# Dense gate and up products in the two-block kernel: one 512-column product for both parts of the tokens, halves added afterwards

## The chip, the cores and the metric

The kernel runs on one core of a Trainium2 chip. The metric is the device time of one launch in microseconds (us); below it is the time of that core from its first to its last instruction where a profile is meant, and the median of timed runs where a time is meant.

## What is computed

The reference runs two blocks of a language model, each of two layers, on 256 tokens of width 1024 in float32: a hybrid attention layer, a dense feed-forward, a state-space layer and a mixture of experts, and then two layers of a second block. The change touches the dense feed-forward of the first block alone:

```
D_MODEL = 1024
SEQ = 256
FFN_DENSE = ((8 * D_MODEL // 3 + 127) // 128) * 128      # 2816

def swiglu(h, w_gu, w_down):
    g, u = jnp.split(h @ w_gu, 2, axis=-1)
    return (jax.nn.silu(g) * u) @ w_down
```

Here `h` is the modulated, normalised hidden state (256 x 1024), `w_gu` is 1024 x 5632 (gate columns, then up columns) and `w_down` is 2816 x 1024.

## The kernel before

**Products in parts.** Every float32 operand of a product is split into an upper part that TensorE takes at its fast rate (`fp32r`) and a lower part, the rest. A product is three matmuls into one sum: upper by upper, upper by lower, lower by upper. Weights come from HBM into `slots`; ScalarE copies a unit's upper part into `uh_dense_w` (`Units.split_hi`, L141), VectorE subtracts it from the raw weights into `ul_dense_w` (`Units.split_lo`, L147). These two buffers hold three units each (`NUNIT`, `depth`), so the upper part of unit n waits until TensorE has used unit n - 3.

**The stage.** `dense` makes 22 units of 256 weight columns by 1024 rows for gate and up, a gate unit (even number) and then the up unit of the same columns, and 11 units for `w_down` behind them. A unit gives two tiles (f = 0, 1) of 128 weight columns by 256 tokens. For each tile `Units.columns` walks the 8 blocks k of 128 rows, with the weights as the stationary operand and the tokens as the moving one: upper weights by upper tokens `hT`, upper weights by lower tokens `hTl_`, lower weights by `hT`, 256 columns each: 24 matmuls for a tile, 44 tiles. Each tile takes the next of the 8 PSUM banks (512 float32 columns), of which it fills 256. The two token tiles `hT` and `hTl_` stand in the trace as `HT` and `HTl`.

**What follows a pair.** When a gate unit and its up unit are done (m odd, i = m - 1 + f), ScalarE writes the silu of the gate tile to `sg`, VectorE multiplies `sg` by the up tile (event `gated`), ScalarE copies the upper part to `hTh` (`split_h_scalar`), VectorE subtracts the lower part into `hTl` (`split_h_vector`). There are two `sg` buffers, so the silu of i waits for `hTl` of i - 2.

**What sets the order.** Nothing is reordered: each engine runs its list as written. ScalarE's loop does, for each n, the upper part of unit n and then the tail of pair m = n - 2 if m is odd. VectorE's loop does the lower part of unit n, and then for f = 0, 1 one step of a side job and the tail of the pair. The side job (`side_vector`, `side_gpsimd`, `side_tensor`) makes the modulation vectors of later layers: GpSimd's queue loads 512 KB pieces into three rotating buffers (`beside` twice, `gate`), VectorE multiplies each by a row and sums it (L158, about 1.2 us), six steps in seven calls. At the end of a job the sums `gcol` go through TensorE (L134, `k_ident,gcol`); in the dense stage the last of these stands in TensorE's list ahead of the last 36 matmuls of the down product. After the dense stage the next layer begins with the sums X.

**Names in the rows.** L134 is a matmul, L141 an activation, L147 a tensor_tensor, L158 the side job's product and sum, L182 a DMA start. `uh`/`ul` are upper and lower weights.

Of the kernel before, what the change touches and what calls it, by code (L numbers as in the profile page):

```python
# [7 lines left out]
R32 = mybir.dt.float32r  # L8
AF = mybir.ActivationFunctionType
# [3 lines left out]
T = 256  # L13
KC = 8
# [324 lines left out]
class Units:  # L339
# [63 lines left out]
    def columns(self, e, n, hT, hTl, o, c0=0, w=128, ready=None, idle=0):  # L403

        hi, lo = self.parts(e, n)
        idle_products(self.S.c, e, o[:, 0:128], idle)
        for k in range(KC):
            if ready:
                e.wait_ge(*ready(k))
            x, y = hi[:, k, c0:c0 + w], lo[:, k, c0:c0 + w]  # L410
            e.matmul(o, x, hT[:, k, :], k == 0, False)
            e.matmul(o, x, hTl[:, k, :], False, False)
            m = e.matmul(o, y, hT[:, k, :], False, k == KC - 1)
        return m

    def rows(self, e, n, hT, hTl, o, h):

# [147 lines left out]
def idle_products(c, e, o, n):  # L565

    for _ in range(n):
        e.matmul(o, c.K["ident"][:, 0:o.shape[0]], c.K["ident"][:, :])
# [1417 lines left out]
def dense(c):  # L1986
# [2 lines left out]
    before = c.hyb  # L1989
    S = c.dense = Stage(c, "dense")  # L1990
    v, a, t, g = S.v, S.a, S.t, S.g
    hT, hTl_ = c.put(24.5, "HT1", [128, KC, T], R32), c.put(32.5, "HTl1", [128, KC, T], R32)
    sg = [c.put(40.5 + i, f"sg{i}", [128, T]) for i in range(2)]
    hTh, hTl = c.put(42.5, "hTh", [128, 22, T], R32), c.put(64.5, "hTl", [128, 22, T], R32)
    units = pair_units("dense", FF)
# [1 line left out]
    U = Units(S, "w", units + down_units("dense", 22), 2048, buffers=[c.put(at, f"u{n}_dense_w", [128, 3, 2048], R32) for n, at in (("h", 86.5), ("l", 110.5))])  # L1997
# [11 lines left out]
    def tensor(e):  # L2009
        c.side_t.until(("dense", ("cols", 0)), ("dense", ("cols", 1)))  # L2010
        turn_tensor(c, e, S, xn, [v.at(("xn", 0)), v.at(("xn", 1))], (6, 5))
        c.side_t.pace = (6, 7)
        for n in range(NU):
            for f in range(2):
                c.side_t.step()
                ps = c.banks.take(("dense", n, f))
                e.wait_ge(*ps.was)
                U.columns(e, n, hT, hTl_, ps.t[:, 0:256], f * 128, ready=lambda k: v.at(("HT", 4 + k // 2)), idle=0 if n or f else 6).then_inc(*t.up(("tile", n, f)))
            U.used(n)
        project_tensor(c, e, S, U, hTh, hTl, NU, [[2 * k, 2 * k + 1] for k in range(11)], lambda k: v.at(("hTl", k)))  # L2020
        c.side_t.until(("dense", "rows"))
        S.t.mark("end")
# [9 lines left out]
    def scalar(e):  # L2032
        e.wait_ge(*before.v.at("attention_end"))
        for n in range(EARLY):
            U.split_hi(e, n)
        norm_scalar(c, e, S, [before.v.at(("X", h)) for h in range(2)])
        before.wait_for(e, "end")
        modulated_scalar(c, e, S, "dense", hT, 0)
        modulated_scalar(c, e, S, "dense", hT, 1)
        for n in range(AHEAD, len(U) + AHEAD):  # L2040
            if EARLY <= n < len(U):
                U.split_hi(e, n)
            m = n - AHEAD
            if 0 <= m < NU and m % 2:
                for f in range(2):
                    i = m - 1 + f
                    ps = c.psum.of(("dense", m - 1, f))
                    e.wait_ge(*t.at(("tile", m - 1, f)))
                    if i > 1:
                        e.wait_ge(*v.at(("hTl", i - 2)))  # L2050
                    else:
                        e.wait_ge(*v.at(("HT", 7)))
                    e.activation(sg[i % 2][:, :], ps.t[:, 0:256], AF.Silu).then_inc(*a.up(("silu", i)))
                    c.psum.leave(("dense", m - 1, f), a)
                    if i:
                        split_h_scalar(e, i - 1)
            if m == NU:
                split_h_scalar(e, 21)
        S.a.mark("end")
# [5 lines left out]
    def vector(e):  # L2065
# [10 lines left out]
        for n in range(AHEAD, len(U) + AHEAD):  # L2076
            if EARLY <= n < len(U):
                U.split_lo(e, n)
            m = n - AHEAD
            if 0 <= m < NU:  # L2080
                for f in range(2):
                    c.side_v.step()
                    if m % 2 == 0:
                        continue
                    i = m - 1 + f
                    ps = c.psum.of(("dense", m, f))
                    e.wait_ge(*t.at(("tile", m, f)))
                    e.wait_ge(*a.at(("silu", i)))
                    e.tensor_tensor(sg[i % 2][:, :], sg[i % 2][:, :], ps.t[:, 0:256], ALU.mult).then_inc(*v.up(("gated", i)))
                    c.psum.leave(("dense", m, f), v)  # L2090
                    if i:
                        split_h_vector(e, i - 1)
            elif m >= NU:
                if m == NU:
                    split_h_vector(e, 21)
                for _ in range(2):
                    c.side_v.step()
# [2104 lines left out]
```

## Time and profile before

| what | value |
|---|---|
| time, median of 3 runs | 2437.43 us |
| lowest and highest of them | 2431.87, 2444.69 us |
| span of the profiled execution | 2436.9 us |
| dense gate and up products in it | about 243.7 to 372.1 us |
| dense down product in it | about 372.2 to 435.9 us |
| mean granted TensorE clock | 0.975 |

The profile has the span of its execution and no other time of it; it lies 0.5 us under the median of the runs. Engines are PE (TensorE matmul), PEld (its weight loads), DVE (VectorE), ACT (ScalarE), POOL (GpSimd), SP. A matmul's record is longer than the distance to the next one, because matmuls overlap; so the price of one is read from the distance between starts, not from its duration. The same holds to a lesser degree for DVE and ACT: a 0.41 us instruction is followed 0.33 us after its start when the next one waits for nothing.

### The profile page before, as it was taken

The numbers are of one execution on the slowest core, as the hardware profiler recorded it, in microseconds if no ns is written. First come the engines' busy times: TensorE is split into PE (matmuls) and PEld (weight loads), VectorE is DVE, ScalarE is ACT, GpSimd is POOL, SyncE is SP. The second block draws the span as 40 slices with busy tenths as digits, with TensorE's granted clock in tenths as the row PEclk, the third lists the DMA queues.
The fourth block names the chain that finished last, engine by engine and source line by source line (L and its number), as shares of the span: only waits on it lengthen the run. The fifth ranks groups of instructions, "written<-read, shape, count | busy, mean of one in ns | idle before, by whom it ended". The sixth has DMA issues, their size and how long they took to land.

```text
span 2436.9 us, 32445 instructions
## 1 busy us (share of the span) xinstructions
PE 2312.8 (95%) x13637; PEld 2022.4 (83%) x13637; DVE 1949.3 (80%) x2194; ACT 1458.3 (60%) x1667; POOL 248.2 (10%) x300
## 2 busy tenths in 40 slices
PE   5998999999999999999999999988999999899998
PEld 4876998988878888888888888777979987887997
DVE  6867878898689998999899899977668866667875
ACT  3344443677477777777777777764555644555562
POOL 1100111111010000000000000102300101320110
PEclk7998999999999999999999999999999999999999
DMA  9754888644589999999999999973234454214551
GB/s 336 236 194 147 291 299 317 244 149 167 186 319 367 388 368 389 367 390 367 388 370 389 361 388 363 402 279 132 91 121 156 173 190 166 94 70 154 193 207 70
DMA packets 146804, 626.31 MB, mean 257 GB/s; under 512 B 19128, under 2 KB 33818, under 8 KB 125146
## 3 DMA queue, kind: packets, MB, share of 16 engines
q1 hardware_dynamic: 125968, 554.39, 60.7%
q0 software_dynamic: 19600, 69.37, 7.9%
q8 instruction: 109, 1.79, 0.3%
q10 hardware_dynamic: 1082, 0.40, 0.1%
q14 instruction: 45, 0.37, 0.0%
HBM read 613.08 MB, written 11.04 MB: 256 GB/s over the span
## 4 chain that ended last, share of the span: by engine, by line
PE 74%; DVE 16%; ACT 5%; DMA 3%; issue 1%; POOL 1%; SPq 0%; ACTq 0%; POOLq 0%; DVEq 0%
PE ps L134 72%; DVE ul_moe_w L147 4%; PE ps L138 2%; DMA slots<-in_moe_w_gu 2%; ACT uh_moe_w L141 1%; DVE eb L147 1%; DMA slots<-in_hyb_mod_w 1%; DVE HT L152 1%; DVE ul_ssm_w L147 1%; DVE gate L155 1%; ACT xn L141 1%; DVE xn L155 0%; DVE ul_in L147 0%; DVE xn L152 0%; DVE X L155 0%
## 5 line engine op out<-in xcount | busy, mean ns | idle before, releaser
L147 DVE TENSOR_TENSOR ul_moe_w<-slots,uh_moe_w 128x2048 fp32r<-128x2048 f32 x334 | 760.4, 2289 | 89.8 <-ACT uh_moe_w L141 88.9
L141 ACT ACTIVATE uh_moe_w<-slots 128x2048 fp32r<-128x2048 f32 x334 | 640.7, 1923 | 178.9 <-PE ps L134 132.6
L134 PE MATMUL ps<-uh_moe_w,XGh 128*128 128x512 f32 x896 | 354.7, 396 | 6.1 <-DVE ul_moe_w L147 4.9
L134 PE MATMUL ps<-uh_moe_w,XGl 128*128 128x512 f32 x896 | 349.4, 390 | 0.0
L134 PE MATMUL ps<-ul_moe_w,XGh 128*128 128x512 f32 x896 | 349.2, 390 | 0.0
L147 DVE TENSOR_TENSOR ul_ffn<-slots,uh_ffn 128x2048 fp32r<-128x2048 f32 x64 | 145.8, 2291 | 79.3 <-ACT uh_ffn L141 79.3
L134 PEld LDWEIGHTS ps<-uh_moe_w,XGh 128*128 128x128 f32 x896 | 168.3, 188 | 45.6 <-DVE ul_moe_w L147 11.2
L134 PE MATMUL ps<-HTf,uh_ffn 128*128 128x256 f32 x704 | 199.4, 283 | 2.0 <-DVE HTlf L147 2.0
L134 PE MATMUL ps<-HTf,ul_ffn 128*128 128x256 f32 x704 | 199.2, 283 | 0.0
L134 PE MATMUL ps<-HTlf,uh_ffn 128*128 128x256 f32 x704 | 199.2, 283 | 0.0
L134 PEld LDWEIGHTS ps<-uh_moe_w,XGl 128*128 128x128 f32 x896 | 168.2, 188 | 35.6
L134 PEld LDWEIGHTS ps<-ul_moe_w,XGh 128*128 128x128 f32 x896 | 168.4, 188 | 33.1
L134 PE MATMUL ps<-uh_moe_w,ehTh 128*128 128x512 f32 x448 | 177.4, 396 | 1.5 <-DVE ul_moe_w L147 1.5
L134 PE MATMUL ps<-ul_moe_w,ehTh 128*128 128x512 f32 x448 | 174.5, 390 | 0.0
L141 ACT ACTIVATE uh_ffn<-slots 128x2048 fp32r<-128x2048 f32 x66 | 125.7, 1915 | 72.2 <-PE ps L134 70.5
L134 PE MATMUL ps<-uh_moe_w,ehTl 128*128 128x512 f32 x448 | 138.2, 390 | 0.0
L134 PEld LDWEIGHTS ps<-HTf,uh_ffn 128*128 128x128 f32 x704 | 135.1, 192 | 2.4 <-DVE HTlf L147 2.4
L134 PEld LDWEIGHTS ps<-HTlf,uh_ffn 128*128 128x128 f32 x704 | 135.1, 192 | 0.0
L134 PEld LDWEIGHTS ps<-HTf,ul_ffn 128*128 128x128 f32 x704 | 135.1, 192 | 0.0
L134 PE MATMUL ps<-HTm,uh_in 128*128 128x256 f32 (+1 forms) x336 | 101.8, 303 | 4.2 <-DVE ul_in L147 3.0
L141 ACT ACTIVATE uh_dense_w<-slots 128x2048 fp32r<-128x2048 f32 x33 | 63.1, 1917 | 66.5 <-PE ps L134 66.5
L134 PEld LDWEIGHTS ps<-uh_moe_w,ehTh 128*128 128x128 f32 x448 | 84.1, 188 | 21.1 <-DVE ul_moe_w L147 4.4
(558 smaller groups left out, 5394.9 us busy)
## 6 DMA issues: line engine op xcount, KB each, us to landing
slots<-in_moe_w_gu SPq DMA_DIRECT2D x111, 2048.0 KB, 9.6
slots<-in_moe_w_down SPq DMA_DIRECT2D x56, 2048.0 KB, 9.2
slots<-in_w_up SPq DMA_DIRECT2D x20, 2048.0 KB, 8.7
slots<-in_w_in SPq DMA_DIRECT2D x14, 2048.0 KB, 8.7
slots<-in_dense_w_gu SPq DMA_DIRECT2D x10, 2048.0 KB, 10.9
slots<-in_ssm_w_in SPq DMA_DIRECT2D x10, 2048.0 KB, 9.8
slots<-in_w_down SPq DMA_DIRECT2D x10, 2048.0 KB, 7.7
slots<-in_dense_w_down SPq DMA_DIRECT2D x5, 2048.0 KB, 11.7
```

The lines of the kernel that those rows point to most:

```text
L134: return self.e.matmul(o, lhsT, rhs, start=start, stop=stop, skip_group_check=skip) if self.e else DONE
L138: return self.e.transpose(o, i, ident[0:n, 0:n]) if self.e else DONE
L141: return self.e.activation(o, i, f, **kw) if self.e else DONE
L147: return self.e.tensor_tensor(o, a, b, op) if self.e else DONE
L152: return self.e.tensor_scalar(o, a, s1, None, op0) if op1 is None else self.e.tensor_scalar(o, a, s1, s2, op0, op1)
L155: return self.e.scalar_tensor_tensor(o, a, s, b, op0, op1) if self.e else DONE
```

## The change

A new method `paired_columns` replaces `columns` in the dense stage. The two token tiles become one tensor `pair` with a leading index for the part, at the same addresses. For each block k the upper weights are multiplied by both parts in one matmul of 512 columns, into the whole bank (upper tokens in columns 0 to 255, lower tokens in 256 to 511), and the lower weights by the upper tokens into columns 0 to 255. A tile is 16 matmuls instead of 24. The sum of the two halves is no longer made in the bank: for each of the 22 pairs of tiles ScalarE copies the second half of the gate tile into `sg` and of the up tile into a new buffer `up_half`, and VectorE adds each to the first half, in PSUM. Then silu and product go on as before.

```
+    def paired_columns(self, e, n, pair, ps, c0, ready, idle):
+
+        hi, lo = self.parts(e, n)
+        idle_products(self.S.c, e, ps[:, 0:128], idle)
+        both, first = ps[:, 0:2 * T].rearrange("p (a t) -> p a t", t=T), ps[:, 0:T]
+        for k in range(KC):
+            e.wait_ge(*ready(k))
+            x, y = hi[:, k, c0:c0 + 128], lo[:, k, c0:c0 + 128]
+            if k == KC - 1:
+                e.matmul(first, y, pair[:, 0, k, :], False, False, True)
+                return e.matmul(both, x, pair[:, :, k, :], False, True, True)
+            e.matmul(both, x, pair[:, :, k, :], k == 0, False, True)
+            e.matmul(first, y, pair[:, 0, k, :], False, False, True)
...
-    hT, hTl_ = c.put(24.5, "HT1", [128, KC, T], R32), c.put(32.5, "HTl1", [128, KC, T], R32)
+    pair = c.put(24.5, "HT1", [128, 2, KC, T], R32)
+    hT, hTl_ = pair[:, 0, :, :], pair[:, 1, :, :]
+    up_half = c.put(134.5, "up_half", [128, T])
...
-                    e.activation(sg[i % 2][:, :], ps.t[:, 0:256], AF.Silu).then_inc(*a.up(("silu", i)))
+                    e.activation(sg[i % 2][:, :], ps.t[:, T:2 * T], AF.Copy).then_inc(*a.up(("gate_half", i)))
+                    up = c.psum.of(("dense", m, f))
+                    e.wait_ge(*t.at(("tile", m, f)))
+                    if i:
+                        e.wait_ge(*v.at(("up", i - 1)))
+                    e.activation(up_half[:, :], up.t[:, T:2 * T], AF.Copy).then_inc(*a.up(("up_half", i)))
+                    e.wait_ge(*v.at(("gate", i)))
+                    e.activation(sg[i % 2][:, :], ps.t[:, 0:T], AF.Silu).then_inc(*a.up(("silu", i)))
...
-                    ps = c.psum.of(("dense", m, f))
-                    e.wait_ge(*t.at(("tile", m, f)))
+                    gate, ps = c.psum.of(("dense", m - 1, f)), c.psum.of(("dense", m, f))
+                    e.wait_ge(*a.at(("gate_half", i)))
+                    e.tensor_tensor(gate.t[:, 0:T], sg[i % 2][:, :], gate.t[:, 0:T], ALU.add).then_inc(*v.up(("gate", i)))
+                    e.wait_ge(*a.at(("up_half", i)))
+                    e.tensor_tensor(ps.t[:, 0:T], up_half[:, :], ps.t[:, 0:T], ALU.add).then_inc(*v.up(("up", i)))
+                    e.wait_ge(*v.now())
                     e.wait_ge(*a.at(("silu", i)))
-                    e.tensor_tensor(sg[i % 2][:, :], sg[i % 2][:, :], ps.t[:, 0:256], ALU.mult).then_inc(*v.up(("gated", i)))
+                    e.tensor_tensor(sg[i % 2][:, :], sg[i % 2][:, :], ps.t[:, 0:T], ALU.mult).then_inc(*v.up(("gated", i)))
```

VectorE's list between two lower parts of weights (`ul_dense_w`) in the third pair of units, before. `s2_ssm` and `beside`/`gate2` belong to the side job, `dense_scalar`, `dense_tensor` and `side_vector` are the events of ScalarE, TensorE and the side job.

```order
L147 TENSOR_TENSOR s2_ssm<-s2_ssm,v_m 128x8 [waits side_vector]
L147 TENSOR_TENSOR sg0<-sg0,ps7 128x256 [waits dense_scalar,dense_tensor]
L147 TENSOR_TENSOR hTl<-sg1,hTh 128x256 [waits dense_scalar]
L158 SCALAR_TENSOR_TENSOR gate2,s1_ssm<-gate2,scrow 128x1024 [waits beside2_landed]
L147 TENSOR_TENSOR sg1<-sg1,ps0 128x256 [waits dense_scalar,dense_tensor]
L147 TENSOR_TENSOR hTl<-sg0,hTh 128x256 [waits dense_scalar]
L147 TENSOR_TENSOR ul_dense_w<-slots,uh_dense_w 128x2048 [waits dense_scalar]
```

The same place now:

```order
L147 TENSOR_TENSOR s2_ssm<-s2_ssm,v_m 128x8 [waits side_vector]
L147 TENSOR_TENSOR ps5<-sg0,ps5 128x256 [waits dense_scalar]
L147 TENSOR_TENSOR ps7<-up_half,ps7 128x256 [waits dense_scalar]
L147 TENSOR_TENSOR sg0<-sg0,ps7 128x256 [waits dense_scalar,dense_vector]
L147 TENSOR_TENSOR hTl<-sg1,hTh 128x256 [waits dense_scalar]
L158 SCALAR_TENSOR_TENSOR gate2,s1_ssm<-gate2,scrow 128x1024 [waits beside2_landed]
L147 TENSOR_TENSOR ps6<-sg1,ps6 128x256 [waits dense_scalar]
L147 TENSOR_TENSOR ps0<-up_half,ps0 128x256 [waits dense_scalar]
L147 TENSOR_TENSOR sg1<-sg1,ps0 128x256 [waits dense_scalar,dense_vector]
L147 TENSOR_TENSOR hTl<-sg0,hTh 128x256 [waits dense_scalar]
L147 TENSOR_TENSOR ul_dense_w<-slots,uh_dense_w 128x2048 [waits dense_scalar]
```

Two adds stand ahead of each product, the product waits for VectorE's own add (`dense_vector`), and both adds wait for ScalarE.

ScalarE's list for one pair, between two upper parts of weights, before:

```order
L141 ACTIVATE uh_dense_w<-slots 128x2048 [waits dense_tensor,weights2_landed]
L141 ACTIVATE sg0<-ps1 128x256 [waits dense_vector]
L141 ACTIVATE hTh<-sg1 128x256
L141 ACTIVATE sg1<-ps2 128x256 [waits dense_vector]
L141 ACTIVATE hTh<-sg0 128x256
L141 ACTIVATE uh_dense_w<-slots 128x2048 [waits dense_tensor] x2
```

and now:

```order
L141 ACTIVATE uh_dense_w<-slots 128x2048 [waits dense_tensor,weights2_landed]
L141 ACTIVATE sg0<-ps1 128x256 [waits dense_vector]
L141 ACTIVATE up_half<-ps3 128x256 [waits dense_tensor]
L141 ACTIVATE sg0<-ps1 128x256 [waits dense_vector]
L141 ACTIVATE hTh<-sg1 128x256
L141 ACTIVATE sg1<-ps2 128x256 [waits dense_vector]
L141 ACTIVATE up_half<-ps4 128x256 [waits dense_tensor]
L141 ACTIVATE sg1<-ps2 128x256 [waits dense_vector]
L141 ACTIVATE hTh<-sg0 128x256
L141 ACTIVATE uh_dense_w<-slots 128x2048
```

The first `sg0<-ps1` is now the copy of the half and the second one the silu, which waits for VectorE's add; the upper part of the next unit stands behind both silus, as it did.

## Rows read from the trace of the kernel before

**Rows 1.** The page: busy time of each engine, and shares of the chain.
```profile
PE 2312.8 (95%) x13637; PEld 2022.4 (83%) x13637; DVE 1949.3 (80%) x2194; ACT 1458.3 (60%) x1667; POOL 248.2 (10%) x300
PE 74%; DVE 16%; ACT 5%; DMA 3%; issue 1%; POOL 1%; SPq 0%; ACTq 0%; POOLq 0%; DVEq 0%
```

**Rows 2.** Busy time by stretch: length, busy us (instructions) of each engine, clock, DMA.
```profile
core 0: us, PE busy (x) PEld busy (x) DVE busy (x) ACT busy (x) POOL busy (x), PEclk, DMA share, GB/s
180.00:243.00 63.00, 51.53 (x264) 42.66 (x264) 46.66 (x92) 28.66 (x55) 4.74 (x9) 0.81 0.41 142
243.00:372.00 129.00, 128.27 (x1070) 128.27 (x1071) 104.52 (x135) 55.15 (x68) 15.82 (x30) 1.00 0.82 299
...
sum 104.00, PE 104.00 PEld 104.00 DVE 84.20 ACT 44.44 POOL 13.71; mean PE 26.00 PEld 26.00 DVE 21.05 ACT 11.11 POOL 3.43
```

**Rows 3.** Groups by shape, 256 to 360 us: out<-in, count, busy, mean ns, idle before.
```profile
L134 PE MATMUL ps<-HTl,uh_dense_w 128*128 128x256 f32 x285 | 80.7, 283 | 0.0
```

**Rows 4.** PE's timeline in a gate unit: start, duration, instruction.
```profile
309.83 0.28 PE L134 MATMUL ps<-HTl,uh_dense_w 128*128 128x256 f32 x1
...
323.99 0.28 PE L134 MATMUL ps<-HT,ul_dense_w 128*128 128x256 f32 x1
```

**Rows 5.** PE's timeline in the down product.
```profile
383.69 0.39 PE L134 MATMUL ps<-uh_dense_w,hTh 128*128 128x512 f32 x1
...
387.99 0.39 PE L134 MATMUL ps<-ul_dense_w,hTh 128*128 128x512 f32 x1
```

**Rows 6.** DVE's timeline, the tail of one pair; in brackets idle time before.
```profile
311.89 1.22 DVE L158 SCALAR_TENSOR_TENSOR gate<-gate,scrow 128x1024 f32<-128x1024 f32 x1
313.04 0.41 DVE L147 TENSOR_TENSOR sg<-sg,ps 128x256 f32<-128x256 f32 x1
313.37 0.42 DVE L147 TENSOR_TENSOR hTl<-sg,hTh 128x256 fp32r<-128x256 f32 x1
313.70 1.22 DVE L158 SCALAR_TENSOR_TENSOR beside<-beside,scrow 128x1024 f32<-128x1024 f32 x1
```

**Rows 7.** ACT's timeline in the same pair.
```profile
313.82 0.38 ACT L141 ACTIVATE sg<-ps 128x256 f32<-128x256 f32 x1 [3.88 <-DVE hTl L147]
314.10 0.41 ACT L141 ACTIVATE hTh<-sg 128x256 fp32r<-128x256 f32 x1
314.41 1.91 ACT L141 ACTIVATE uh_dense_w<-slots 128x2048 fp32r<-128x2048 f32 x1
```

**Rows 8.** DVE's waits, 243 to 372 us: who for whom, us, times, longest.
```profile
DVE ul_dense_w L147 <- ACT uh_dense_w L141: 15.7, 13, 3.5
DVE beside L158 <- DMA beside<-in_ssm_mod_w: 3.4, 2, 2.2
DVE gate L158 <- DMA gate<-in_ssm_mod_w: 0.9, 1, 0.9
```

**Rows 9.** DVE's timeline at the first pair.
```profile
253.95 1.22 DVE L158 SCALAR_TENSOR_TENSOR beside<-beside,scrow 128x1024 f32<-128x1024 f32 x1
257.80 2.29 DVE L147 TENSOR_TENSOR ul_dense_w<-slots,uh_dense_w 128x2048 fp32r<-128x2048 f32 x1 [0.48 <-ACT uh_dense_w L141]
```

**Rows 10.** DVE's timeline at unit 24 (the third of the down product).
```profile
375.40 2.29 DVE L147 TENSOR_TENSOR ul_dense_w<-slots,uh_dense_w 128x2048 fp32r<-128x2048 f32 x1 [0.56 <-ACT uh_dense_w L141]
```

**Rows 11.** ACT's timeline, upper part of unit 26, released when unit 23 is used.
```profile
383.49 1.92 ACT L141 ACTIVATE uh_dense_w<-slots 128x2048 fp32r<-128x2048 f32 x1 [3.58 <-PE ps L134]
```

**Rows 12.** DVE's waits, 372 to 436 us.
```profile
DVE ul_dense_w L147 <- ACT uh_dense_w L141: 4.4, 5, 1.2
DVE gate L158 <- DMA gate<-in_moe_mod_w: 3.4, 2, 2.7
DVE beside L158 <- DMA beside<-in_moe_mod_w: 3.0, 2, 1.7
```

**Rows 13.** DVE's and PE's timelines at the end of the side job.
```profile
425.49 0.17 DVE L147 TENSOR_TENSOR gcol<-gcol,v_m 128x8 f32<-128x8 f32 x1
...
425.80 2.02 PE L134 MATMUL ps<-k_ident,gcol 128*128 128x128 f32 x16 [1.61 <-DVE gcol L147]
```

**Rows 14.** Groups by shape, whole span: DVE operations that read PSUM.
```profile
L161 DVE COPY Sm<-ps 128x256 f32<-128x256 f32 x8 | 3.3, 414 | 0.0
L155 DVE SCALAR_TENSOR_TENSOR cu<-ps,v_f,cu 128x254 f32<-128x254 f32 x44 | 21.2, 482 | 1.6
```

More of the change, by code:

```diff
@@ L2017, in tensor @@
                 e.wait_ge(*ps.was)
-                U.columns(e, n, hT, hTl_, ps.t[:, 0:256], f * 128, ready=lambda k: v.at(("HT", 4 + k // 2)), idle=0 if n or f else 6).then_inc(*t.up(("tile", n, f)))
+                U.paired_columns(e, n, pair, ps.t, f * 128, lambda k: v.at(("HT", 4 + k // 2)), 0 if n or f else 6).then_inc(*t.up(("tile", n, f)))
             U.used(n)
```

## The prediction, made before the changed kernel was run

> **What bounds the kernel now.** I read the page first, then the busy time by stretch, then the timelines of the dense stage. TensorE is busy 95% of the span and holds 74% of the chain [rows 1]; in the dense gate and up stretch it is busy 128.27 of 129 us at the full granted clock, with VectorE at 104.52 and ScalarE at 55.15 [rows 2]. So TensorE sets the end of this stretch. The timeline shows at what rate: matmuls of 256 columns start every 14.16 / 118 = 0.120 us (the row at 323.99 is 118 matmuls behind the one at 309.83) [rows 4], whatever their 283 ns records say. VectorE is not the bound, but it isn't far: its idle time is 15.7 us of waiting for the upper parts of weights [rows 8], which ScalarE writes when TensorE gives a buffer free, so VectorE waits there because TensorE paces it. In the 104 us from 256 to 360, TensorE does 285 / 32 = 8.91 pairs of units (32 of these matmuls in a pair) [rows 3], a pair each 11.67 us; VectorE is busy 84.20 us of it [rows 2], or 9.45 us for a pair.
>
> **What the products save.** Matmuls of 512 columns start every 4.30 / 19 = 0.2263 us in the down product [rows 5]. A merged matmul replaces two of 0.120, so it saves 0.240 - 0.226 = 0.0137 us, and the third matmul stays at 0.120. There are 44 tiles x 8 = 352 of them: 4.8 us, or 0.44 us for a pair. That is the whole gain: the same columns flow, only 352 starts go away. No row shows a moving operand made of two strips; the end on the other side is that it starts as two matmuls of 256 would, and saves 0. I take 4.8, since output width and weights are those of rows 5.
>
> The Trainium skill ("TensorE: Matmul & The Clock Gate", section "Wait — 56ns, not 53.3ns?") gives the start-to-start time as N / 2.4 GHz plus a fixed 2.5 ns or so. By that a merge would save 2.5 ns, an estimate of 0.9 us in all; the rows here disagree (120 ns where that rule gives 109), and I go by the rows.
>
> **What the sums cost.** Per pair there are four more copies on ScalarE and four more adds on VectorE. The copies are off the path: ScalarE is busy 55 of 129 us [rows 2]; a copy from PSUM is about the silu's 0.38 us [rows 7], 44 of them under 17 us, and the copy of the gate half of the second tile runs under VectorE's side step of 1.15 us [rows 6]. Where that step is left out (one call in seven) the add waits up to 0.4 us, some three times in the stage: 1 us at most, in the range. The adds and their waits are VectorE's:
>
> (a) The tail of one tile is now product 0.33 and lower part 0.33, 0.66 us [rows 6]. New: gate add; silu starts when it ends (0.41 + 0.04 of handing over); silu 0.38; handing over 0.04: the product starts 0.87 us after the gate add did. The up add fits under that. Then 0.66 as before. So 0.87 more for a tile, 1.74 for a pair. The 0.04 is my estimate from gaps of 0.02 to 0.04 us between such pieces in the chain; the 0.41 is that of the product that reads PSUM [rows 6].
>
> (b) The next unit's upper part. ScalarE's list has silu, `hTh`, and then the split of 1.91 us [rows 7]. Before, the silu of the second tile was free to run while VectorE was in its side step: it starts at 313.82, VectorE's step at 313.70, and the split is under way at 314.41 [rows 6, 7]. Now that silu waits for the gate add behind the side step. From the start of that add: 0.45 to the silu, 0.28 and 0.31 to the split (distances of starts in rows 7), 1.91 for it, 0.04: VectorE can begin the lower part 2.99 us later. Its own tail takes 0.87 + 0.66 = 1.53. So VectorE idles 1.46 us once in each pair, whichever engine is ahead. It is queued in front of the lower part for which TensorE waits; that is the place where the change costs.
>
> Sum for a pair on VectorE: 9.45 + 1.74 + 1.46 = 12.65 us, if no side load is late; late side loads cost 3.4 + 0.9 us in the present stage [rows 8], 0.48 for a pair, and with them 13.13. TensorE would need 11.67 - 0.44 = 11.23. So VectorE with ScalarE becomes the pace, 1.0 to 1.46 us slower for a pair than the present one. Lost cover: the 2.2 us a pair that VectorE idled.
>
> **How late the stage ends.** The first pair already makes unit 4's lower part late: side step at 253.95, tail 0.87 + 0.33 (there is no earlier lower part yet), side step 1.15, gate add at about 257.45, plus 2.99: 260.45 instead of 257.80 [rows 9], 2.65 us. Ten pairs on is unit 24 (now at 375.40 [rows 10]): 10.0 to 14.6 more, 12.7 to 17.3 us late. Unit 24's lower part is done at 377.7 now and TensorE begins with it when unit 23 is used, at 383.4 [rows 11]: 5.7 us of lead, so TensorE begins unit 24 late by 7.0 to 11.6 us. In the down product VectorE has nothing new and TensorE runs on. But TensorE also waits there for the side job's `gcol` (1.61 us now [rows 13]), which VectorE makes 50.1 us behind unit 24's start; of the waits on the way about 3.8 us are for upper parts (4.4 less the 0.56 at unit 24 itself) [rows 10, 12] and vanish when VectorE is late; the 6.4 us for side loads [rows 12] are three-buffer waits and I let them stay. So `gcol`, and with it the end of the stage, is late by 12.7 - 3.8 = 8.9 to 17.3 us. I take the middle, 13.1: what is given back of upper-part waits comes partly again as side-load waits. Behind it the next layer starts as it did, shifted. Span 2436.9, median 2437.43: **2437.4 + 13.1 = 2450.5 us**.
>
> No row shows a VectorE add that writes PSUM. Among those that read it, the copy takes 0.414 and the dearest sort of this size 0.482 [rows 14]: at that price each pair costs up to 4 x 0.07 = 0.28 more, 2.8 us in ten pairs. A cheaper one isn't in the rows; I keep 0 for that end. The upper end is so 17.3 + 2.8 = 20 us, 2457.5.
>
> The Trainium skill ("VectorE: DVE Perf Modes", section "The TRN2 errata") lists a VectorE operation on a PSUM source at 62 cycles more than one in SBUF, an estimate of 65 ns for each add, about 2.6 us in ten pairs. The rows don't show this difference on reading: 0.41 from PSUM, 0.42 from SBUF [rows 6].
>
> **Rivals.** (1) Handing over costs next to nothing and TensorE stays the pace. VectorE's work alone is 9.45 + 4 x 0.33 = 10.8 us for a pair, under TensorE's 11.23; it decides by whether (a) and (b) hold less than 0.4 us beyond the adds. Then the time is 2437.4 - 4.8 = 2432.6, not slower. For it: VectorE idles 2.2 us a pair now. Against: ScalarE's and VectorE's lists stand in the order that makes (b). (2) The lag comes back in the down product: VectorE has 3.8 + 6.4 us of waits there; if all go, `gcol` is late by 2.5 to 7.1 us and TensorE by 7.0 less the 1.6 it waits now: 5.4 to 7, about 2443.5. Against: late side loads follow VectorE's own use. (3) TensorE, stopped 1 to 3 us in front of every second unit, is granted the lower clock. Such a fall is seen where it waits long (0.81 in 180 to 243, some of it at 1.2 GHz [rows 2]). TensorE has near 2 us to spare in each pair, so some stretches at 1.2 GHz hide; if one falls late, some 3 us more: 2453.5. (4) The merged matmul is no faster than two: with VectorE as pace nothing changes, 2450.5; under rival 1 it gives 2437.4.
>
> **How the numbers follow.** Forecast 0.68, rival 1 0.12, rival 2 0.12, rival 3 0.05, rival 4 in its second form 0.03. A measurement of this kernel can tell about 0.5% from no change, 12.2 us. Two thirds of the forecast's span of 8.9 to 20 us lie above that: 0.46, with rival 3 0.51 slower. The rest of the forecast (0.22) and rivals 1, 2 and 4 make 0.47 for no change; faster by over 0.5% has no case that reaches it, 0.02. The range goes from 2436, which leaves out most of rival 1, to 2458, the end with dear adds; inside are the forecast's bounds and rival 2.
>
> **What would show it.** In the changed kernel: merged matmuls starting 0.226 + 0.120 us a block; VectorE waiting near 1.5 us for the upper part behind every second pair of tails, and hardly elsewhere; ScalarE's silu waiting for VectorE's add; TensorE waiting for lower parts in front of even units from about the eighth on, a pair each 12.6 to 13.1 us there; a longer wait than 1.6 us for `gcol`. The prediction is wrong if VectorE starts unit 24's lower part less than 8 us later than now, if TensorE shows no waits inside the stage, or if adds take more than 0.5 us.

## The result and the profile after

The changed kernel takes 2464.79 us (median of 5 runs, 2460.66 to 2465.60) against 2437.43 us; the ratio is 1.0102, with a 95% interval of 1.0086 to 1.0119. It is slower, by 21 to 29 us, where 13 were forecast. The profiled execution has a span of 2463.0 us and a mean granted clock of 0.974.

On the page, TensorE does 352 matmuls fewer and the share of VectorE in the chain goes from 16 to 22% [rows 1]:

```profile
PE 2321.4 (94%) x13285; PEld 2009.8 (82%) x13285; DVE 1965.8 (80%) x2238; ACT 1472.9 (60%) x1711; POOL 247.4 (10%) x300
PE 62%; DVE 22%; DMA 8%; ACT 6%; issue 2%; POOL 1%; SPq 0%; DVEq 0%; ACTq 0%; POOLq 0%
```

The busy time by stretch shows where (columns as in [rows 2]):

```profile
246.00:390.00 144.00, 132.11 (x721) 114.26 (x721) 114.72 (x170) 67.11 (x106) 15.35 (x29) 0.95 0.73 263
320.00:328.00 8.00, 7.05 (x25) 6.08 (x26) 7.81 (x13) 2.18 (x7) 1.06 (x2) 0.57 0.73 245
348.00:356.00 8.00, 7.20 (x32) 6.68 (x33) 5.88 (x11) 1.07 (x3) 1.57 (x3) 0.62 0.56 197
447.00:455.00 8.00, 7.16 (x29) 6.44 (x30) 3.51 (x7) 2.34 (x2) 0.00 (x0) 0.62 0.71 242
```

Gate and up run from 246.23 to 389.91, 143.7 us instead of 128.6 (243.73 to 372.32). TensorE is busy for 132.11 of 144 us, and the granted clock, 1.00 all through the stage before, falls in three stretches to 0.57 to 0.62 over 8 us, that is to the lower level of 1.2 GHz for most of each. In what follows the **stage** runs from the start of the first gate matmul to the start of the last `hTl` matmul of the down product: 191.7 us before, 213.8 us after, so 22.1 more. The other 4 us of the two spans lie ahead of it (2.5) and behind it (1.5); the start of the stage lies between 238 and 246 us in the kernels below whatever they change in it, so I count those 4 as scatter between executions.

VectorE's timeline through one pair (start, duration, instruction, in brackets the idle time before and its releaser), where before [rows 6] stood:

```profile
262.90 2.29 DVE L147 TENSOR_TENSOR ul_dense_w<-slots,uh_dense_w 128x2048 fp32r<-128x2048 f32 x1 [1.29 <-ACT uh_dense_w L141]
...
269.61 0.42 DVE L147 TENSOR_TENSOR ps<-sg,ps 128x256 f32<-128x256 f32 x1
269.94 0.42 DVE L147 TENSOR_TENSOR ps<-up_half,ps 128x256 f32<-128x256 f32 x1
270.55 0.42 DVE L147 TENSOR_TENSOR sg<-sg,ps 128x256 f32<-128x256 f32 x1 [0.19 <-ACT sg L141]
270.88 0.42 DVE L147 TENSOR_TENSOR hTl<-sg,hTh 128x256 fp32r<-128x256 f32 x1
271.22 1.22 DVE L158 SCALAR_TENSOR_TENSOR beside<-beside,scrow 128x1024 f32<-128x1024 f32 x1
...
272.36 0.42 DVE L147 TENSOR_TENSOR ps<-sg,ps 128x256 f32<-128x256 f32 x1
272.70 0.42 DVE L147 TENSOR_TENSOR ps<-up_half,ps 128x256 f32<-128x256 f32 x1
273.31 0.42 DVE L147 TENSOR_TENSOR sg<-sg,ps 128x256 f32<-128x256 f32 x1 [0.19 <-ACT sg L141]
273.65 0.42 DVE L147 TENSOR_TENSOR hTl<-sg,hTh 128x256 fp32r<-128x256 f32 x1
275.35 2.29 DVE L147 TENSOR_TENSOR ul_dense_w<-slots,uh_dense_w 128x2048 fp32r<-128x2048 f32 x1 [1.29 <-ACT uh_dense_w L141]
```

and ScalarE's at its end, where [rows 7] stood:

```profile
272.82 0.39 ACT L141 ACTIVATE sg<-ps 128x256 f32<-128x256 f32 x1 [0.83 <-DVE ps L147]
273.10 0.41 ACT L141 ACTIVATE hTh<-sg 128x256 fp32r<-128x256 f32 x1
273.41 3.72 ACT L141 ACTIVATE uh_dense_w<-slots 128x2048 fp32r<-128x2048 f32 x2
```

This is the loop of the prediction: the silu waits for the gate add (272.82), the upper part of the next unit starts behind it (273.41), and VectorE stands 1.29 us for it at the end of the pair. VectorE's waits from unit 4's lower part to unit 24's, 262.90 to 400.21 (who for whom, us, times, longest):

```profile
DVE ul_dense_w L147 <- ACT uh_dense_w L141: 15.2, 11, 2.5
DVE sg L147 <- ACT sg L141: 3.6, 19, 0.2
DVE ps L147 <- ACT up_half L141: 2.5, 1, 2.5
```

These ten pairs take 137.31 us (VectorE busy 110.45) where they took 117.60 (busy 95.56). TensorE's stops in the stage, from its timeline:

```profile
292.95 0.47 PE L134 MATMUL ps<-HT,uh_dense_w 128*128 128x512 f32 x1 [1.34 <-ACT up_half L141]
...
305.41 0.47 PE L134 MATMUL ps<-HT,uh_dense_w 128*128 128x512 f32 x1 [0.98 <-ACT up_half L141]
...
320.95 0.77 PE L134 MATMUL ps<-HT,uh_dense_w 128*128 128x512 f32 x1 [4.03 <-ACT up_half L141]
...
348.81 3.78 PE L134 MATMUL ps<-k_ident,gcol 128*128 128x128 f32 x16 [5.30 <-DVE gcol L147]
...
402.56 0.50 PE L134 MATMUL ps<-uh_dense_w,hTh 128*128 128x512 f32 x1 [1.44 <-DVE ul_dense_w L147]
...
447.84 1.41 PE L134 MATMUL ps<-k_ident,gcol 128*128 128x128 f32 x5 [4.19 <-DVE gcol L147]
```

The first three name ScalarE's `up_half`, but the copy was not what held them: they are the first matmuls of units 8, 10 and 12, and VectorE's row shows that the lower part came in last,

```profile
318.51 2.29 DVE L147 TENSOR_TENSOR ul_dense_w<-slots,uh_dense_w 128x2048 fp32r<-128x2048 f32 x1 [1.28 <-ACT uh_dense_w L141]
...
348.58 0.17 DVE L147 TENSOR_TENSOR gcol<-gcol,v_m 128x8 f32<-128x8 f32 x1
```

which is done at 320.80; TensorE starts at 320.95. The second row is the one that the prediction did not have. There is a `gcol` in the **middle** of the stage too, from the side job of the state-space layer. Before, its rows were (VectorE's timeline, then TensorE's)

```profile
332.15 0.17 DVE L147 TENSOR_TENSOR gcol<-gcol,v_m 128x8 f32<-128x8 f32 x1
```

```profile
333.11 1.95 PE L134 MATMUL ps<-k_ident,gcol 128*128 128x128 f32 x16
```

so that TensorE came to it 0.8 us after it was written, and waited for nothing. Now it is written at 348.58 and TensorE stands 5.30 us for it.

In sum VectorE's waits for upper parts hardly grew (13.8 us in the same ten pairs before); but there VectorE waited while TensorE was busy, and now TensorE comes to stand behind it. The sum for TensorE in gate and up, an estimate: 6.4 us for lower parts, 5.3 for `gcol`, and in the two stretches at the lower clock (1 - 0.57) x 8 + (1 - 0.62) x 8 = 6.5, less 2.7 that the merge saves (below): 15.5, against 15.1 measured. In the down product 4.19 - 1.61 = 2.6 more for `gcol` [rows 13], 1.4 for unit 24, 3.0 by the clock: 7.0, and 63.1 became 70.1.

### The profile page after: what moved, and what is told of

It reads as the page before. It is cut to its first block, busy times and chain, and to the rows that moved or that the text cites. A ratio compares the mean times of both kernels' runs of the same rounds, so it can differ in the third digit from the quotient of the medians.

```text
span 2463.0 us, 31824 instructions
## 1 busy us (share of the span) xinstructions
PE 2321.4 (94%) x13285; PEld 2009.8 (82%) x13285; DVE 1965.8 (80%) x2238; ACT 1472.9 (60%) x1711; POOL 247.4 (10%) x300
## 4 chain that ended last, share of the span: by engine, by line
PE 62%; DVE 22%; DMA 8%; ACT 6%; issue 2%; POOL 1%; SPq 0%; DVEq 0%; ACTq 0%; POOLq 0%
PE ps L134 60%; DVE ul_moe_w L147 5%; DMA slots<-in_moe_w_gu 4%; PE ps L138 2%; DVE ul_dense_w L147 2%; ACT uh_moe_w L141 2%; DVE beside L158 1%; DVE eb L147 1%; DVE ul_ssm_w L147 1%; ACT uh_dense_w L141 1%; DMA slots<-in_hyb_mod_w 1%; DVE HT L152 1%; DMA gate<-in_moe_mod_w 1%; DVE gate L158 1%; DVE gate L155 1%
## 5 line engine op out<-in xcount | busy, mean ns | idle before, releaser
L134 PEld LDWEIGHTS ps<-uh_moe_w,XGh 128*128 128x128 f32 x896 | 168.3, 188 | 47.8 <-DVE ul_moe_w L147 13.8
L134 PE MATMUL ps<-HT,uh_dense_w 128*128 128x512 f32 x352 | 125.2, 407 | 7.7 <-ACT up_half L141 6.4
```

The lines of the kernel that those rows point to most:

```text
L134: return self.e.matmul(o, lhsT, rhs, start=start, stop=stop, skip_group_check=skip) if self.e else DONE
```

## The experiments

Each kernel ran beside the kernel before on one chip. Runs of one kernel scatter by 6 to 11 us to each side, so the ratios with their intervals decide on times, and stretches of single profiles show where the time lies in one execution. In the table the waits are TensorE's for `gcol` in the middle and at the end of the stage.

| kernel | ratio [95%] | stage, us | gate and up, us | `gcol` waits, us |
|---|---|---|---|---|
| before | 1 | 191.7 | 128.6 | 0, 1.6 |
| after | 1.0102 [1.0086, 1.0119] | 213.8 | 143.7 | 5.3, 4.2 |
| e1 merge, no sums | 1.0001 [0.9989, 1.0012] | 192.5 | 129.8 | 2.1, 1.2 |
| e2 sums, no merge | 1.0081 [1.0062, 1.0100] | 215.3 | 145.5 | 4.8, 4.2 |
| e3 up tiles only | 1.0019 [1.0007, 1.0032] | 196.9 | 133.4 | 3.4, 2.1 |
| e4 gate tiles only | 1.0095 [1.0075, 1.0115] | 210.7 | 144.4 | 5.1, 2.9 |
| e5 upper part first | 1.0050 [1.0027, 1.0073] | 202.5 | 136.1 | 6.4, 3.4 |
| e8 adds ahead | 1.0024 [1.0008, 1.0039] | 201.2 | 134.6 | 4.6, 3.4 |
| e6 after, spread later | 1.0085 [1.0054, 1.0116] | 205.6 | 139.1 | 0, 3.0 |
| e9 e3, spread later | 1.0008 [0.9991, 1.0024] | 190.0 | 126.8 | 0, 1.7 |
| e10 e8, spread later | 1.0004 [0.9991, 1.0018] | 191.6 | 125.9 | 0, 2.7 |
| e11 e5, spread later | 1.0056 [1.0042, 1.0071] | 194.7 | 129.7 | 0, 2.6 |
| e12 before, spread later | 1.0013 [1.0000, 1.0025] | 191.1 | 128.6 | 0, 1.1 |
| e13 e1, spread later | 1.0004 [0.9988, 1.0019] | 189.1 | 125.9 | 0, 1.8 |
| e14 after, last spread behind | 1.0074 [1.0057, 1.0091] | 204.7 | 142.6 | 6.3, 0 |
| e17 after, both | 1.0056 [1.0035, 1.0076] | 202.0 | 139.8 | 0, 0 |
| e16 before, last spread behind | 0.9994 [0.9982, 1.0007] | 188.0 | 128.6 | 0, 0 |
| e15 e8, both | 0.9982 [0.9969, 0.9995] | 185.6 | 126.2 | 0, 0 |

### Which part of the change costs: e1 and e2

e1 keeps the merged products and drops copies and adds (the lower token part's product is made and not added):

```
-                    e.activation(sg[i % 2][:, :], ps.t[:, T:2 * T], AF.Copy).then_inc(*a.up(("gate_half", i)))
...
-                    e.activation(up_half[:, :], up.t[:, T:2 * T], AF.Copy).then_inc(*a.up(("up_half", i)))
-                    e.wait_ge(*v.at(("gate", i)))
...
-                    e.tensor_tensor(gate.t[:, 0:T], sg[i % 2][:, :], gate.t[:, 0:T], ALU.add).then_inc(*v.up(("gate", i)))
-                    e.wait_ge(*a.at(("up_half", i)))
-                    e.tensor_tensor(ps.t[:, 0:T], up_half[:, :], ps.t[:, 0:T], ALU.add).then_inc(*v.up(("up", i)))
```

> The merged 512-column products alone: both copies and both adds of the halves are left out, so the product with the lower parts of the tokens does not reach the result. Loop theory (ScalarE and VectorE wait for each other around the gate add, and that sets the pace): without the adds TensorE is the pace again, 352 merges x 13.7 ns = 4.8 us less than before, 2432.7 us, VectorE idling about 1.8 us a pair for upper parts. Work theory (each added VectorE operation costs its own time): the same 2432.7. TensorE theory (the merged matmul is slow, or TensorE's lower clock makes the loss): the time stays well above before, 2450 or more.

e2 keeps the sums and takes the merge away:

```
-            e.matmul(both, x, pair[:, :, k, :], k == 0, False, True)
+            e.matmul(first, x, pair[:, 0, k, :], k == 0, False, True)
+            e.matmul(ps[:, T:2 * T], x, pair[:, 1, k, :], False, k == KC - 1, True)
```

> The 24 matmuls of before for each tile, but upper weights by lower tokens go to the second half of the bank, and the copies and adds of the change stay. Loop theory: the pace is VectorE's and ScalarE's, 12.5 us for a pair with three side steps and more with four, above TensorE's 11.5, so the time is that of the changed kernel within 3 us, 2462 to 2468. Work theory: the same. TensorE theory: 2437 to 2440, since the products are those of before.

The sums alone carry the loss (stage 215.3, after 213.8; time 1.0081, after 1.0102). The merge alone gave nothing (1.0001). Its pace stands in TensorE's timeline of e1:

```profile
309.91 0.40 PE L134 MATMUL ps<-HT,uh_dense_w 128*128 128x512 f32 x1
310.14 0.28 PE L134 MATMUL ps<-HT,ul_dense_w 128*128 128x256 f32 x1
310.26 0.40 PE L134 MATMUL ps<-HT,uh_dense_w 128*128 128x512 f32 x1
...
315.90 0.40 PE L134 MATMUL ps<-HT,uh_dense_w 128*128 128x512 f32 x1
```

From 309.91 to 315.90 are 17 blocks k, one every 0.3524 us. Three matmuls of 0.120 are 0.360, so a merge saves 7.6 ns, not 13.7, and 352 of them 2.7 us, not 4.8. In e1 even that went: TensorE, a little faster, came to the middle `gcol` ahead of VectorE, stood 2.08 us, and the granted clock over 331 to 339 was 0.79.

e13 takes this meeting away: in e1, TensorE's side step is two calls later, so that the spread stands two tiles further down its list:

```
-                c.side_t.step()
+                for _ in range(0 if n < 1 else 2 if n >= 21 else 1):
+                    c.side_t.step()
```

> Merged products without copies and adds (the lower token part's product is made and left out of the sum) and TensorE's side step two calls later. Mine (a merge is worth 7.6 ns, and the wait for gcol with its clock fall ate it up in e1_merge_no_sums): 2437.4 less 2.7, about 2435, range 2434 to 2436.5. Rival by the prediction's 13.7 ns: 2432.6. Rival (the merge gives nothing even there): 2437 to 2439.

Gate and up take 125.9 us against 128.6: 2.7 us, as 352 x 7.6 ns say. The stage keeps 2.6 of it (189.1). The timed ratio, 1.0004 with an interval of 0.15% to each side, can neither show nor exclude 2.7 us in 2437 (0.11%), so the size stands on the profile.

### Work or order: e3, e4, e5, e8

e3 and e4 do the merge, the copies and the adds for half of the tiles each, and so have the same number of them. Both take the call of `paired_columns` for one kind of unit and the old call of `columns` for the other. e3 keeps the up tiles' and drops

```
-                    e.activation(sg[i % 2][:, :], ps.t[:, T:2 * T], AF.Copy).then_inc(*a.up(("gate_half", i)))
...
-                    e.wait_ge(*v.at(("gate", i)))
...
-                    e.tensor_tensor(gate.t[:, 0:T], sg[i % 2][:, :], gate.t[:, 0:T], ALU.add).then_inc(*v.up(("gate", i)))
```

and e4 keeps the gate tiles' and drops

```
-                    e.activation(up_half[:, :], up.t[:, T:2 * T], AF.Copy).then_inc(*a.up(("up_half", i)))
...
-                    e.tensor_tensor(ps.t[:, 0:T], up_half[:, :], ps.t[:, 0:T], ALU.add).then_inc(*v.up(("up", i)))
```

> Merged products and the sum of the halves for up tiles alone; gate tiles as before. Half of the merges, copies and adds stay. Loop theory: no silu waits for VectorE, so the next unit's upper part is not held up; VectorE needs 9.45 + 2 x 0.45 = 10.4 us for a pair, TensorE 11.45: TensorE is the pace and the time is 2.4 us under before, 2435 (2432 to 2438). Work theory: half of the loss stays, 2450.

> Merged products and the sum of the halves for gate tiles alone; up tiles as before. As many merges, copies and adds as with up tiles alone, but each silu waits for VectorE's add. Loop theory: the 0.87 us wait in each tail and the late upper part behind the second silu both stay, so VectorE needs about 12.3 us for a pair and the loss stays nearly whole, 2460 (2456 to 2465). Work theory: half of the loss, 2450, as with up tiles alone.

VectorE's waits in e3, from 240 to 395,

```profile
DVE ul_dense_w L147 <- ACT uh_dense_w L141: 10.7, 11, 2.5
...
DVE ps L147 <- ACT up_half L141: 4.1, 2, 3.7
```

and in e4:

```profile
DVE ul_dense_w L147 <- ACT uh_dense_w L141: 18.4, 12, 3.3
DVE sg L147 <- ACT sg L141: 10.4, 20, 0.5
```

In e3 the silu waits for nobody, as before; in e4 it waits for the gate add, and 28.8 us of these waits stand where e3 has 10.7 and 4.1 for up tiles. Equal work, 1.0019 against 1.0095: the cost is in the place of the gate add ahead of the silu, not in the adds. In e4, which has no `up_half`, TensorE's stops for late lower parts are named as such:

```profile
PE ps L134 <- DVE ul_dense_w L147: 7.7, 5, 3.9
```

e5 keeps all work of the changed kernel and puts the next unit's upper part between the two tails on ScalarE:

```
                 for f in range(2):
                     i = m - 1 + f
+                    if f and n + 1 < len(U):
+                        U.split_hi(e, n + 1)
```

> The changed kernel with one line of ScalarE's list moved: the upper part of the next unit is made between the two tails of a pair instead of behind the second silu. The work of every engine is the same. Loop theory: VectorE's idle 1.29 us in each pair in front of the even unit's lower part goes (ten pairs, 13 us), VectorE needs about 12.0 us for a pair where before it needed 11.8, it is only 3 to 4 us late by unit 24, and the time is 2437 to 2446, nearest 2440. Work theory (what VectorE adds is itself the loss): the work is unchanged, so 2455 or more.

e8 keeps it too, and puts the four adds of a pair together ahead of the side steps and the tails, with a second buffer for the up half (the free `xn`), and the splits of `hTh` behind the next upper part:

```
+                    for f in range(2):
...
+                        e.tensor_tensor(gate.t[:, 0:T], sg[f][:, :], gate.t[:, 0:T], ALU.add).then_inc(*v.up(("gate", i)))
+                    for f in range(2):
...
+                        e.tensor_tensor(ps.t[:, 0:T], up_half[f], ps.t[:, 0:T], ALU.add).then_inc(*v.up(("up", i)))
```

> The same operations as the changed kernel in another order: both gate halves are copied and added at the start of a pair's tail, then both up halves, then the side steps and products; silus run under the side steps, and both upper parts of the gated tiles and their lower parts follow behind the next unit's split (a second buffer for the up half). Loop theory: no engine waits in the chain, VectorE needs 9.56 + 4 x 0.34 + 0.5 for late side loads = 11.4 us a pair, TensorE 11.3: the loss goes, 2436 to 2443, nearest 2439. Work theory: the operations are the same, so 2455 or more.

With the same work they give back half and three quarters of the loss, 1.0050 and 1.0024, but less than I expected. VectorE's waits, 240 to 395, in e5

```profile
DVE ps L147 <- ACT sg L141: 8.0, 8, 3.7
DVE sg L147 <- ACT sg L141: 4.2, 22, 0.2
DVE ul_dense_w L147 <- ACT uh_dense_w L141: 4.0, 2, 2.6
```

and in e8:

```profile
DVE ul_dense_w L147 <- ACT uh_dense_w L141: 6.1, 4, 2.4
DVE ps L147 <- ACT xn L141: 5.3, 4, 3.2
```

The wait for upper parts, 17.6 us from 240 to 395 in the changed kernel, fell to 4.0 and 6.1. What I missed was new waits (the second gate half now stands behind the upper part, 8.0 us in e5), and the meeting: TensorE still stood 6.4 and 4.6 us for the middle `gcol`.

### The meeting in the middle: e6, e9, e10, e11, e12

The same later side step, in the changed kernel and in e3:

> The changed kernel with TensorE's side job two tiles later in its list (caught up at the end of the gate and up products), so that the spread of the state-space layer's sums, for which TensorE waited 5.3 us in the middle of the stage, comes 5.6 us later. Meeting theory (that wait stops TensorE, and the stopped TensorE then holds up VectorE by 2.5 and 1.2 us, and its clock falls): 4 to 6 us less than the changed kernel, 2459 to 2461. Loop alone (the handovers alone make the loss and the wait is TensorE's slack): within 1.5 us of the changed kernel, 2463 to 2466.

> Merged products and sums for up tiles alone (that kernel took 0.2% more than before) with TensorE's side job two tiles later. Meeting theory: the 3.4 us wait for the state-space layer's sums in the middle of the stage, and the lower clock behind it, go; 2444 becomes 2438 to 2440, no difference from before that can be measured. Loop alone: the time stays 2443 to 2445.

In e6 the middle wait is gone, the ten pairs of VectorE take 132.75 us (257.93 to 390.68) instead of 137.31, and the stage 8.2 less; the timed gain is smaller than that (1.0085 against 1.0102), its runs scatter from 2449.6 to 2465.2 us, and the profiled one is the second fastest. A part came back as waits for lower parts, TensorE's for `up_half`, which are again first matmuls of even units:

```profile
PE ps L134 <- ACT up_half L141: 8.1, 4, 4.3
PE ps L134 <- DVE gcol L147: 3.0, 1, 3.0
PE ps L134 <- DVE ul_dense_w L147: 2.6, 1, 2.6
```

e9 comes down to the time of the kernel before (1.0008), with half of the merges: its gate and up take 126.8. By times alone the move of the middle spread is not clear of noise in any one pair of kernels (1.0102 to 1.0085, 1.0019 to 1.0008, below 1.0024 to 1.0004 and 1.0074 to 1.0056; e5 to e11 shows none): what it is worth stands on the profiles. e10 and e11 are e8 and e5 with the same step, e12 is the kernel before with it:

> The kernel with the adds ahead (e8_adds_ahead) and TensorE's side step two calls later. Mine (what was left there is the meeting at gcol and the clock behind it): its 4.6 us wait in the middle of the stage goes and with it the fall of the granted clock behind it (6.8 us at half, about 3 us lost): 2443.5 less 4 to 6, so 2437.5 to 2439.5, the same as the kernel before. Rival (VectorE's remaining waits, 6.1 for upper parts and 5.3 for the up tiles' halves, set the end): unchanged, 2442 to 2444.

> The kernel with the upper part between the two tails (e5_upper_part_first) and TensorE's side step two calls later. Mine: the gcol wait of 6.4 us in the middle goes, and TensorE then waits a part of it for lower parts of weights: 2441 to 2444 from 2447.2. Rival (the waits between ScalarE and VectorE set the end): unchanged, 2446 to 2448.

> The kernel before, with TensorE's side step two calls later alone. Mine: TensorE came 0.8 us behind gcol in the middle of the stage and waited for nothing, so a later step gives nothing: 2436.5 to 2438.5, ratio 1.000. Rival (the later step is a gain in itself, and the variants with it owe it that): 2432 to 2435.

e12 gains nothing, so the variants owe nothing to the move as such. e10 shows the change at its best: TensorE is busy in all of 125 us at the full clock, with all copies and adds in place,

```profile
241.00:366.00 125.00, 125.00 (x717) 109.03 (x717) 114.55 (x172) 68.31 (x107) 15.82 (x30) 1.00 0.83 301
```

and takes the 125.9 us of e13, which has none of them. Yet its stage is 191.6, for at the end TensorE stands for the last `gcol`, and the clock falls (0.79 over 420 to 428):

```profile
421.18 1.18 PE L134 MATMUL ps<-k_ident,gcol 128*128 128x128 f32 x5 [2.70 <-DVE gcol L147]
```

e11 was a miss in its time: its profile has a stage of 194.7, 7.8 less than e5, but its runs (2440.4 to 2451.9 us) are no faster. The profiled run is the fastest of them; what the others lost, this profile cannot tell, and it stays open.

### The meeting at the end: e14 to e17

The last `gcol` is not needed in this stage (its result is for the experts' layer). Here its spread stands behind the down product on TensorE, and VectorE's two copies of it behind the sums X (the same edit stands in both lists):

```
-                yield
-                yield
+                for _ in range(24 if name == "moe" else 2):
+                    yield
                 spread(e, side.t, ("gate", name), side.v.at(("gcol", name)), gcol, c.side_banks)
```

> The changed kernel, the last spread of gcol moved from the end of the down product to behind it on TensorE, and VectorE's two copies of its result behind the next layer's sums. Mine (the last meeting costs its wait of 4.2 us, about 2.5 us by the lower clock behind it, and the spread's own 1.8; VectorE's copies cost 1.3 to 2 at the new place): 2464.8 less 6 to 7, 2457 to 2459. Rival (TensorE would wait as long for late lower parts): 2463 to 2465.

> The changed kernel with TensorE's side step two calls later (as e6_spread_two_calls_later) and the last spread behind the down product. Mine (what is left is the handover loop alone): 2449 to 2453, 12 to 16 over the kernel before, which is what the prediction's sum held for it. Rival (the meetings only mirror VectorE's lateness): 2455 to 2457, as e6.

> The kernel before with the last spread behind the down product: the control. Mine: its wait of 1.6 us and the spread's 1.8 leave the stage, VectorE's copies cost 1.3 to 2 behind it: 2437.4 less 1 to 2, ratio 0.9992 to 0.9996, not to be told from 1. Rival (the move is a gain of its own): 2430 to 2433.

> The variant with the adds ahead and the side step two calls later (e10_adds_ahead_spread_later), with the last spread behind the down product. Mine (its gate and up part takes 125.9 us against 128.6 and loses it again at the last meeting, by a 2.7 us wait and the clock behind it): 2431 to 2433.5, ratio 0.998 to 0.999. Rival (the stage's end is set by VectorE anyway): 2435 to 2437.

e14 takes 9.0 us from the stage and brings the ratio from 1.0102 to 1.0074. e17 has no meeting left, and what remains is the loop: 1.0056 [1.0035, 1.0076], or 13.6 us [8.5, 18.5], and a stage 14.0 longer than that of e16. Its TensorE waits for lower parts alone (the first of these rows is again units 8, 10 and 12, the second unit 22, the first of the down product), and the granted clock falls behind the longest two of these stops (columns as in [rows 2]):

```profile
PE ps L134 <- ACT up_half L141: 6.4, 3, 4.1
PE ps L134 <- DVE ul_dense_w L147: 3.8, 1, 3.8
```

```profile
320.00:328.00 8.00, 6.97 (x24) 6.00 (x25) 7.81 (x11) 2.25 (x7) 1.05 (x2) 0.57 0.73 241
386.00:394.00 8.00, 7.89 (x23) 6.27 (x24) 7.78 (x15) 1.54 (x6) 1.45 (x3) 0.64 0.61 199
```

So the 14.0 us are, by the same estimate as above, 10.2 of stops and (1 - 0.57) x 8 + (1 - 0.64) x 8 = 6.3 by the clock, less 2.7 for the merge. Of 0.0102 the loop, with the clock behind its own stops, is 0.0056 and the two meetings, with the clock behind them, 0.0046, or 11 us, give or take 6 by the two intervals. In the stages of single profiles the two moves do not add up (e6 takes 8.2 us from the stage, e14 9.0, both 11.7); in the times they do (0.0017 and 0.0028), but with intervals too wide to decide. e16, the control, is not to be told from 1.

e15 has all parts of the change, the adds ahead and both meetings moved. TensorE's only waits from 240 to 475 lie behind the stage, in the next layer (at 432.08 and 435.88):

```profile
PE ps L134 <- DVE HTl L147: 1.3, 1, 1.3
PE ps L138 <- DVE xn L152: 0.7, 1, 0.7
```

Its gate and up take 126.2 us against 128.6 in e16, with the same 59.4 for the down product. At 0.9982 [0.9969, 0.9995] it is the one kernel of the seventeen here whose interval lies below 1, and only just: about 4.4 us faster than the kernel before. By the profiles the merge with its sums gives 2.4 of it; the rest would be the move of the last spread, which the time of e16 neither shows nor excludes. So, with its order mended and both meetings moved, the change itself is worth very little.

## Why the prediction was right, and where it was wrong

**The mechanism was right for about half of the loss;** the time was missed, 13 us forecast and 21 to 29 measured, above the end of the range. The prediction said that VectorE with ScalarE becomes the pace by the gate add ahead of the silu and the upper part behind it. e2 shows that the sums do it, e4 and e3 that the gate add does, e5 and e8 that its order does. Rival 1 (TensorE stays the pace) falls with the stops; rival 4 falls with 0.3524 us a block, which lies about halfway between it (0.360) and the forecast (0.346); rival 2 (the lag given back) falls, since of VectorE's time from unit 24's lower part to `gcol` 2.8 us came back (50.1 to 47.3), not 10.

**Terms that held.** The first pair: 2.65 us forecast, and unit 4's lower part starts at 262.90 - 246.23 = 16.67 us into the stage instead of 257.80 - 243.73 = 14.07, so 2.60. The wait for the upper part: 1.46 forecast, 1.29 measured. The adds cost 0.42 us, as the product from PSUM did [rows 6], and unit 8 is the first to come late. By the Trainium skill ("VectorE: DVE Perf Modes", section "The TRN2 errata") an add would have been an estimated 65 ns dearer for its PSUM source; the adds' 424 and 423 ns beside the 414 of the copy in [rows 14] and the 0.42 of `hTl`, which reads SBUF alone, don't show it.

**Terms mis-sized.**
- The merge: 4.8 us forecast, 2.7 measured (e13), 2.4 with the sums (e15 against e16). What failed there is the row it was read from: 0.2263 us was the distance among matmuls of 512 columns alone [rows 5]; alternating with 256 the block is 0.3524 and not 0.346. By the rule of the Trainium skill ("TensorE: Matmul & The Clock Gate", section "Wait — 56ns, not 53.3ns?") a merge saves an estimated 2.5 ns; the measured 7.6 lie between that and the forecast.
- The tail of a tile: 0.87 us from gate add to product forecast, 0.94 measured (269.61 to 270.55). Two adds and 0.19 of waiting stand there; over ten pairs 20 x 0.07 = 1.4 us.
- The pace: ten pairs at 12.65 to 13.13 are 126.5 to 131.3 us; they took 137.3. VectorE's work, with the short waits inside the tails, was 2.8 more than the upper end held (1.4 by the tail, 1.1 since these ten pairs had 95.56 before and not 10 x 9.45). It waited 3.2 more elsewhere: 2.5 for a tile that TensorE had not finished and 1.2 more for an upper part, both just behind the stop at `gcol`, with the other waits together 0.5 less than the sum held. Without that stop they took 132.75 (e6) and 133.47 (e17), still above the upper end, by the tail and the heavier pairs.

**The step that failed** is the one from the pace to the lateness: ten pairs of 12.65 to 13.13 us, by which unit 24's lower part is "12.7 to 17.3 us late" and "TensorE begins unit 24 late by 7.0 to 11.6". Counted from the start of the stage (2.5 us later than before), VectorE began that lower part 22.3 us late (400.21 against 375.40), and TensorE began unit 24 16.8 us late (402.56 above, against this row of before):

```profile
383.23 0.39 PE L134 MATMUL ps<-uh_dense_w,hTh 128*128 128x512 f32 x1
```

I had looked for the tie between the engines at the last unit and at the last `gcol`, and missed the one in the middle, where the lead was 0.8 us. From there the loss ran in a ring: VectorE late, TensorE stopped for 5.3 us, the granted clock at the lower level for most of 8 us behind it, the up tile late, VectorE waiting for it. The prediction let VectorE's lateness flow to TensorE; the way back stood in its sum at nothing, without a reason. At the end `gcol` was 19.5 us late (this row against [rows 13], less the 2.5), where the sum had 8.9 to 17.3:

```profile
447.53 0.17 DVE L147 TENSOR_TENSOR gcol<-gcol,v_m 128x8 f32<-128x8 f32 x1
```

With the 2.5 us by the clock behind it these are the 22.1 of the stage. About 1 us of it is a late side load: VectorE stood 3.75 us for the load of `gate` just ahead of this `gcol`, and 2.69 before.

**The clock** was rival 3, with a chance of 0.05 and 3 us if it fell once, a price that no row of the prediction gave. It fell three times, each behind a stop of 4 us or more. The third, behind the last `gcol`, stretched the last 36 matmuls and the spread from 9.6 to 12.1 us.

**The sum.** For the loop alone the forecast of 13.1 us and the measured 13.6 [8.5, 18.5] of e17 agree, but in part by luck: the forecast's 13.1 came by way of a late last `gcol` and held no clock, while e17 has that `gcol` out of the stage and 6.3 us of its 14.0 come by the clock. e6, which keeps the last `gcol` where the forecast had it, ends its stage 13.9 us late in its one profile, but its times are 20.7 us [13.2, 28.3] longer than those of the kernel before. The range ended at 2458 because its upper end took the dear adds, but neither the middle meeting nor a fall of the clock; the loss by these was outside all of its cases.

## What to carry to other kernels

When an engine becomes later by a step, list every place where the others meet it, with the lead that each has now, and start with the smallest: here the 0.8 us at a side job's spread were used up well before the 5.7 at the last unit. A new operation between two engines is priced by what is queued behind its wait (the next upper part behind the silu), and the same operations ahead of the side steps cost 0.24%, or nothing measurable with the middle spread moved, where they had cost 1.02%. Price a stop of TensorE at more than its length, since the granted clock may fall behind it.

## What the runs showed of the hardware

- Matmuls of 512 and 256 columns in turn, each with its own weights, start a pair every 0.3524 us (e1); those of 512 alone start every 0.2263 [rows 5], those of 256 alone every 0.120 [rows 4].
- The granted clock fell behind each stop of TensorE of 3.35 us and more in these stages, and stayed at the lower level for several us: 0.57 over 8 us with a stop of 4.03, 0.62 with 5.30 and with 4.19. Behind shorter stops it fell at times: 0.79 over 8 us with 1.77 (e11), 2.08 (e1), 2.65 (e6) and 2.70 (e10); but it stayed at 1.00 behind 0.98 and 1.34 and, in other kernels, behind 1.71 (e9), 1.80 (e13), 2.11 (e3), 2.64 (e11), 2.88 (e4) and 2.96 (e6). So among these the length of the stop alone doesn't tell.
- VectorE's adds into PSUM took 0.42 us, no more than its operations of the same size into SBUF (0.42).
